# Three plain fp32 output units per feed-forward stage in place of four, and the high part of h made by ScalarE

## The chip, the cores and the metric

The kernel runs on the eight cores of one Trainium2 chip. Each core computes 64 of 512 prompt tokens (with six more ahead of them, which the convolutions look back on) and up to two of eight decode tokens; weights are not split, so every core streams all of them. The metric is the device time of one execution in microseconds (us), which is that of the slowest core.

## The reference

One inference step of a decoder trunk of two layers, all in fp32. Layer 0 mixes tokens by gated linear attention and retention, layer 1 by a short gated convolution; each mixer is followed by a normalization and a gated feed-forward block with a convolution, and another normalization:

```python
def conv_ffn(x, s_ffn, w_in, w_dw, b_dw, w_out):
    u = x @ w_in
    c, s_ffn = causal_dwconv(u, s_ffn, w_dw, b_dw)
    a, g = jnp.split(c, 2, axis=-1)
    return (jax.nn.silu(g) * a) @ w_out, s_ffn

    for layer in range(DEPTH):
        ...
        x = layer_norm(ALPHA * x + h, ln1_g[layer], ln1_b[layer])
        h, sf = conv_ffn(x, st_ffn[layer], w_ffn_in[layer], w_ffn_dw[layer], b_ffn_dw[layer], w_ffn_out[layer])
        x = layer_norm(ALPHA * x + h, ln2_g[layer], ln2_b[layer])
```

The model width is 1024, the hidden width of a feed-forward block 2816. The outputs are the tokens' new rows and the new states.

## The kernel before

**Units.** All weights come in 100 units of 1 MB (128 partitions by 2048 values), which SyncE loads in the order of use into a ring of six, later nine slots (w_raw, late_raw); a slot comes free when TensorE is through with its unit. For accuracy a unit is split: ScalarE writes its high part, rounded to fp32r (w_hi, late_hi, line 982), VectorE the rest (w_lo, late_lo, line 1189), and TensorE makes three products of it with the two parts of the other operand (lines 617 to 619). A *plain* unit (those in PLAIN) is not split: TensorE multiplies it as fp32, as it was loaded (project_plain, line 830).

**Stages.** The order of work is: the input projection and the attention mixer, its output projection, norm 0, feed-forward stage 0, norm 1, the short convolution mixer ("sc"), norm 2, feed-forward stage 1, norm 3. A feed-forward stage has eleven groups. Each takes two input units, which give 512 columns of u (rows_of), and one output unit (project or project_plain), which multiplies the 256 rows of h of the group. On TensorE the output unit of a group stands three groups behind its input units (LAG = 3), so the last three groups of output units have no input units between them.

**A group's way.** TensorE makes the rows; ScalarE copies them off PSUM (u_tok, line 1122); TensorE turns them; ScalarE scales them into u and copies the last rows (newest, lines 1143 and 1144); VectorE adds the other taps of the convolution (conv, lines 1486 to 1490); ScalarE applies silu (gate, line 1148, act_g); VectorE multiplies (hidden, line 1497) and splits h into h_hi (line 1505) and h_lo (line 1507); TensorE multiplies with the output unit. Where the output unit is plain, h is not split.

**What sets the order.** Each engine's program is written out by hand, as a loop over the groups in which steps of neighbouring groups alternate, and each engine works strictly in that order. ScalarE and VectorE split units between these steps, up to a unit that split_to names. Round i of the loops before:

```python
# ScalarE                        # VectorE
copy_rows(ROW[l] + i, 4)         hidden(l, i - 2)   # with h_hi, h_lo
gate(l, i - 2)                   conv(l, i - 1)
newest(l, i - 1)                 split_to(...)
split_to(...)
```

The two loops run two rounds beyond the last group. In rounds 9 and 10 ScalarE's limit reaches to the end of the stage, and in the first stage one unit beyond it; VectorE's goes up one unit a round from round 9 to round 11. After the loop norm(n) (from line 1435 on for VectorE) first splits one more unit, then adds the two halves of the projection to the residual (xn, line 1444) as TensorE finishes them, and normalizes.

Of the kernel before, what the change touches and what calls it, by code (L numbers as in the profile page):

```python
# [22 lines left out]
ACT = mybir.ActivationFunctionType  # L23
# [63 lines left out]
def ffn_out_units(l):  # L87

    at, out = U_FFN[l], []
    for i in range(NQ + LAG):  # L90
        at += 2 * (i < NQ)
        if i >= LAG:
            out.append(at)
            at += 1
    return out


PLAIN_GROUPS = (3, 6, 9, 10)
PLAIN = {ffn_out_units(l)[i] for l in range(DEPTH) for i in PLAIN_GROUPS}


# [22 lines left out]
def splits_up_to(n):  # L124

    return sum(m <= n for m in HI_SLOT)
# [140 lines left out]
def build(nc, x_slots, x_rows, w_low, w_units, gate_up, vecs_in, tabs_in, masks_in, gla_in, ret_in, ln_rows, ret_rows, gla_row,  # L267
# [4 lines left out]
    def sem(name):  # L272
        if name not in made:
            made[name] = ctx.enter_context(nc.semaphore(name))
        return made[name]
# [5 lines left out]
    def sb(name, shape, dt=F32, offset=None):  # L281

        n = int(np.prod(shape[1:])) * (1 if dt == U8 else 4)
        o = at[0] if offset is None else offset
        if offset is None:
            at[0] += n + -n % 64
        assert at[0] <= base + room, (name, at[0] - base - room)
        return nc.alloc_sbuf_tensor_at(name, shape, dt, offset=o)
# [5 lines left out]
    with ctx:  # L294
# [72 lines left out]
        h = sb("h", [P, NF, NT])  # L367
        last = [sb("last%d_sb" % l, [P, NU, 2 + NSAMP]) for l in range(DEPTH)]
        lastc = sb("lastc_sb", [P, KD, 2 + NSAMP])
        h_hi, h_lo = sb("h_hi", [P, NF, NT], F32R), sb("h_lo", [P, NF, NT], F32R)  # L370
# [12 lines left out]
        def cols(b, n, width=NT, rows=P):  # L383

            return ps[0:rows, b, 0:n * width].rearrange("p (n w) -> p n w", w=width)

        def vec(name, i=0, n=1):
            o, _ = VEC[name]
            return vecs[:, o + i:o + i + n]
# [35 lines left out]
        h_ready, out_done, x_ready = sem("h_ready"), sem("out_done"), sem("x_ready")  # L425
        plain_group = [i in PLAIN_GROUPS for i in range(NQ)]
        plain_group = plain_group + [False] * N_GROUPS + plain_group

        def h_splits(g):
            return plain_group[:g + 1].count(False)  # L430

        GROUP = {0: 0, "sc": NQ, 1: NQ + N_GROUPS}
# [529 lines left out]
        def _(e):  # L962
# [154 lines left out]
            def copy_rows(r, tiles):  # L1117

                e.wait_ge(rows_done, r + 1)
                if r >= 4:  # L1120
                    e.wait_ge(turned, group_of[r - 4] + 1)
                e.activation(u_tok[:, r % 4, 0:tiles * P], ps[0:NT, ROWS[r % 2], 0:tiles * P], ACT.Copy, scale=tab("is_token", NT)).then_inc(rows_copied, 1)  # L1122

            def ffn(l):
                for i in range(NQ + 2):
                    if i < NQ:
                        copy_rows(ROW[l] + i, 4)
                    if i > 1:
                        gate(l, i - 2)
                    if 0 < i <= NQ:  # L1130
                        newest(l, i - 1)
                    if i < NQ:
                        split_to(U_FFN[l] + 2 * i + max(0, i - LAG) + 1 + AHEAD + {NQ - 2: 1, NQ - 1: -1}.get(i, 0))

            def newest(l, i):

                g = GROUP[l] + i
                b = cols(TURNED[g % 2], 4)
                e.wait_ge(turned, g + 1)
                if g >= 3:  # L1140
                    e.wait_ge(sem("h_whole"), g - 2)
                for f in range(4):
                    e.activation(u[:, i % 3, f, :], b[:, f, :], ACT.Identity, bias=vec("ffn_w%d" % l, 3 * NU + 4 * i + f), scale=vec("ffn_w%d" % l, 2 * NU + 4 * i + f))  # L1143
                e.activation(last[l][:, 4 * i:4 * i + 4, :], b[:, :, W - 2:NT], ACT.Copy).then_inc(sem("last_made%d" % l), 1)

            def gate(l, i):
                e.wait_ge(sem("conv_made"), NQ * l + i + 1)
                e.activation(act_g[:, i % 2, :, :], u[:, i % 3, 2:4, :], ACT.Silu).then_inc(sem("silu_made"), 1)
# [21 lines left out]
        def _(e):  # L1170
# [10 lines left out]
            def split_to(limit):  # L1181

                while at_split[0] < min(limit, N_UNITS):
                    n = at_split[0]
                    at_split[0] += 1
                    if n in PLAIN:
                        continue
                    e.wait_ge(hi_made, splits_up_to(n))
                    e.tensor_tensor(low(n), raw(n), lead_of(n).bitcast(F32), ALU.subtract).then_inc(lo_made, 1)  # L1189
# [281 lines left out]
            def ffn(l):  # L1471
                for i in range(NQ + 2):
                    if i > 1:
                        hidden(l, i - 2)
                    if 0 < i <= NQ:
                        conv(l, i - 1)
                    split_to(U_FFN[l] + (2 * i + max(0, i - LAG) + 1 + AHEAD if i < NQ - 2 else 3 * NQ + min(0, i - NQ)))

            def conv(l, i):
                g = GROUP[l] + i  # L1480
                b, t = cols(TURNED[g % 2], 4), u[:, i % 3]
                wl = "ffn_w%d" % l

                e.wait_ge(sem("last_made%d" % l), i + 1)
                for f in range(4):
                    ins = e.scalar_tensor_tensor(t[:, f, 1:W], b[:, f, 0:W - 1], vec(wl, NU + 4 * i + f), t[:, f, 1:W], ALU.mult, ALU.add)
                e.tensor_tensor(t[:, :, W:NT], t[:, :, W:NT], past[:, l, 4 * i:4 * i + 4, :], ALU.add)
                link(ins)
                for f in range(4):
                    ins = e.scalar_tensor_tensor(t[:, f, 2:W], b[:, f, 0:W - 2], vec(wl, 4 * i + f), t[:, f, 2:W], ALU.mult, ALU.add)  # L1490
                ins.then_inc(sem("conv_made"), 1)

            def hidden(l, i):
                n = GROUP[l] + i
                e.wait_ge(sem("conv_made"), NQ * l + i + 1)
                e.wait_ge(sem("silu_made"), NQ * l + i + 1)
                e.tensor_tensor(h[:, 2 * i:2 * i + 2, :], u[:, i % 3, 0:2, :], act_g[:, i % 2, :, :], ALU.mult).then_inc(sem("h_whole"), 1)
                if not plain_group[n]:
                    parts_of_h(n, i)

            def parts_of_h(n, i):

                t = slice(2 * i, 2 * i + 2)
                e.wait_ge(sem("h_whole"), n + 1)
                e.tensor_copy(h_hi[:, t, :], h[:, t, :]).then_inc(sem("h_hi_made"), 1)
                e.wait_ge(sem("h_hi_made"), h_splits(n))
                e.tensor_tensor(h_lo[:, t, :], h[:, t, :], h_hi[:, t, :].bitcast(F32), ALU.subtract).then_inc(h_ready, 1)  # L1507

# [3 lines left out]
            for j in range(N_GROUPS):  # L1512
                g = GROUP["sc"] + j
                b, t, cj = cols(TURNED[g % 2], 6), u[:, j % 3], ch[:, j % 2]
# [178 lines left out]
```

## Time and profile before

| | |
|---|---|
| Median of 3 runs | 455.55 us (454.01, 455.55 and 479.92) |
| The profiled execution | 453.03 us |
| Span of its slowest core, from the first to the last instruction | 451.0 us |
| Spans of the other cores | 447.2 to 450.8 us |
| TensorE (PE) busy | 417.9 us (93%) |
| VectorE (DVE) busy | 350.8 us (78%) |
| ScalarE (ACT) busy | 263.3 us (58%) |
| Loaded and stored by DMA | 114.60 MB |

The profile is that of the slowest core. Its times are microseconds from the first instruction. PE is TensorE's products, PEld its weight loads, which run beside them. The recorded ends of products are modelled, and products overlap: one is recorded as 0.39 us long where the next starts 0.23 us later. So what a unit costs PE is read from one unit's start to the next one's, or from the chain of waits. In a timeline, brackets hold the idle time of the engine ahead of a row and what ended it. PEclk is the share of TensorE's full clock that was granted; 1.00 is 2.4 GHz, 0.50 is 1.2 GHz.

### The profile page before, as it was taken

Reading aid. Unit: us, or ns where it says so; the run is one execution under the profiler, and the core shown is the slowest. Engines: PE = TensorE matmul, PEld = TensorE weight load, DVE = VectorE, ACT = ScalarE, POOL = GpSimd, SP = SyncE. Lnnn points to the kernel's source line nnn. Section 1 sums busy time; section 2 is a strip of 40 time slices with the busy share of each in tenths; the row PEclk is TensorE's granted clock in tenths of the full one; section 3 lists DMA queues with packets and bytes.
Section 4 is the critical chain, followed back from the end, with each engine's and each line's share of the span. In section 5 each row is a group of like instructions: output and inputs, shape, how many; then the busy total and the mean of one; then the engine's idle time right before and its main releaser. Section 6 shows DMA issues by size and latency. Waiting matters only on the chain.

```text
span 451.0 us, 6385 instructions; the slowest of 8 cores (447.2 to 451.0 us)
## 1 busy us (share of the span) xinstructions
PE 417.9 (93%) x2434; PEld 303.0 (67%) x2434; DVE 350.8 (78%) x637; ACT 263.3 (58%) x334; POOL 28.3 (6%) x40
## 2 busy tenths in 40 slices
PE   7899598999999998999999999899978999999993
PEld 7778597999999975565556653577744666656550
DVE  1648694653761477999999886889999999999855
ACT  3546720212541545699878676567564798789640
POOL 4006100000032000100000000000000000000000
PEclk9979698999999999899999999899998999999998
DMA  7999500222600999999999999999999999999700
GB/s 212 338 335 328 167 2 1 93 95 94 203 12 9 285 312 340 345 311 332 344 345 338 344 347 345 318 323 327 347 334 328 318 318 338 335 347 344 278 8 24
DMA packets 17711, 114.60 MB, mean 254 GB/s; under 512 B 2189, under 2 KB 2453, under 8 KB 5010
## 3 DMA queue, kind: packets, MB, share of 16 engines
q1 hardware_dynamic: 16306, 109.94, 73.5%
q0 software_dynamic: 1376, 4.26, 2.9%
q8 instruction: 19, 0.31, 0.3%
q14 instruction: 10, 0.08, 0.1%
HBM read 112.35 MB, written 1.84 MB: 253 GB/s over the span
## 4 chain that ended last, share of the span: by engine, by line
PE 58%; DVE 30%; DMA 6%; issue 3%; ACT 3%; SPq 0%; DVEq 0%; ACTq 0%
PE ps L617 15%; PE ps L619 14%; PE ps L618 14%; DVE w_lo L1189 10%; DMA w_raw<-w_units 6%; DVE late_lo L1189 6%; PE ps L830 5%; DVE x_tok L1457 1%; DVE xn L1453 1%; PE ps L884 1%; DVE ln_stats L1445 1%; PE ps L891 1%; DVE xn L1444 1%; PE ps L745 1%; PE ps L916 1%
## 5 line engine op out<-in xcount | busy, mean ns | idle before, releaser
L1189 DVE TENSOR_TENSOR w_lo<-w_raw,w_hi 128x2048 fp32r<-128x2048 f32 x57 | 129.7, 2299 | 22.9 <-ACT w_hi L982 22.8
L982 ACT ACTIVATE w_hi<-w_raw 128x2048 fp32r<-128x2048 f32 x57 | 107.5, 1912 | 11.6 <-DMA w_raw<-w_units 10.6
L617 PE MATMUL ps<-w_hi,xp_hi 128*128 128x256 f32 (+1 forms) x280 | 84.8, 303 | 1.0 <-DVE w_lo L1204 1.0
L618 PE MATMUL ps<-w_hi,xp_lo 128*128 128x256 f32 (+1 forms) x280 | 81.7, 292 | 0.0
L619 PE MATMUL ps<-w_lo,xp_hi 128*128 128x256 f32 (+1 forms) x280 | 81.6, 291 | 0.0
L617 PEld LDWEIGHTS ps<-w_hi,xp_hi 128*128 128x128 f32 (+1 forms) x280 | 53.3, 190 | 4.8 <-issue 2.8
L619 PE MATMUL ps<-w_lo,x_hi 128*72 128x512 f32 (+1 forms) x148 | 55.6, 376 | 0.0
L617 PE MATMUL ps<-w_hi,x_hi 128*72 128x512 f32 (+1 forms) x136 | 52.9, 389 | 0.7 <-DVE late_lo L1189 0.7
L618 PEld LDWEIGHTS ps<-w_hi,xp_lo 128*128 128x128 f32 (+1 forms) x280 | 53.5, 191 | 0.0
L619 PEld LDWEIGHTS ps<-w_lo,xp_hi 128*128 128x128 f32 (+1 forms) x280 | 53.5, 191 | 0.0
L618 PE MATMUL ps<-w_hi,x_lo 128*72 128x512 f32 (+1 forms) x136 | 51.6, 380 | 0.0
L1122 ACT ACTIVATE u_tok<-ps,tabs 72x512 f32<-72x512 f32 (+1 forms) x30 | 19.6, 653 | 35.8 <-PE ps L619 26.8
L1189 DVE TENSOR_TENSOR late_lo<-late_raw,w_hi 128x2048 fp32r<-128x2048 f32 x14 | 31.7, 2286 | 0.0
L617 PE MATMUL ps<-late_hi,x_hi 128*72 128x512 f32 (+1 forms) x80 | 30.1, 376 | 0.0
L1033 ACT ACTIVATE v_tok<-ps 128x256 f32<-128x256 f32 x12 | 4.6, 385 | 42.9 <-PE ps L619 42.9
L618 PE MATMUL ps<-late_hi,x_lo 128*72 128x512 f32 (+1 forms) x80 | 29.6, 370 | 0.0
L617 PE MATMUL ps<-w_hi,h_hi 128*72 128x512 f32 x64 | 25.8, 403 | 3.6 <-DVE h_lo L1507 3.0
L1143 ACT ACTIVATE u<-ps,vecs 128x72 f32<-128x72 f32 x88 | 28.6, 403 | 0.0
L619 PEld LDWEIGHTS ps<-w_lo,x_hi 128*72 128x72 f32 x148 | 20.9, 141 | 11.1
L982 ACT ACTIVATE w_hi<-late_raw 128x2048 fp32r<-128x2048 f32 x14 | 26.5, 1910 | 2.7 <-DMA late_raw<-w_units 2.7
L617 PEld LDWEIGHTS ps<-w_hi,x_hi 128*72 128x72 f32 x136 | 19.2, 142 | 12.2 <-issue 2.0
L618 PEld LDWEIGHTS ps<-w_hi,x_lo 128*72 128x72 f32 x136 | 19.2, 141 | 11.0 <-issue 0.9
(253 smaller groups left out, 704.5 us busy)
## 6 DMA issues: line engine op xcount, KB each, us to landing
w_raw<-w_units SPq DMA_DIRECT2D x72, 1024.0 KB, 14.1
late_raw<-w_units SPq DMA_DIRECT2D x27, 1024.0 KB, 14.6
rows<-ln_rows POOLq DMA_DIRECT2D x8, 288.0 KB, 11.4
xp_raw<-x_slots SPq DMA_DIRECT2D x4, 512.0 KB, 9.5
w_raw<-w_units SPq DMA_DIRECT2D x2, 512.0 KB, 10.6
tabs<-tabs_in SPq DMA_DIRECT2D x1, 817.0 KB, 18.2
ret_new<-f_r POOLq DMA_DIRECT2D x1, 768.0 KB, 10.8
ss_r<-ret_in SPq DMA_DIRECT2D x1, 512.0 KB, 25.8
```

What stands on the lines that cost most here:

```text
L617: e.matmul(out, hi, wh, start=start, stop=False)
L618: e.matmul(out, lo, wh, start=False, stop=False)
L619: return e.matmul(out, hi, wl, start=False, stop=stop)
L745: mm = e.matmul(ps[:, 4, i * DV:(i + 1) * DV], kr_tok[:, c, i * RDK:(i + 1) * RDK], v, start=(c == 0 and i == 0), stop=(c == LAST), skip_g ...
L830: mm = e.matmul(ps[0:NT, ACCUM[i], :], h[:, kk + f, :], w[:, f, i * HALF:(i + 1) * HALF], start=kk + f == 0, stop=kk + f == NF - 1)
L884: e.matmul(out, x_hi[:, k, :], wh[:, k % 4, :], start=k == 0, stop=False)
L891: mm = e.matmul(out, x_lo[:, k, :], wh[:, k % 4, :], start=False, stop=False)
L982: e.activation(lead_of(n), raw(n), ACT.Copy).then_inc(hi_made, 1)
L1033: ins = e.activation(v_tok[:, v % 3, :], src, ACT.Copy)
L1122: e.activation(u_tok[:, r % 4, 0:tiles * P], ps[0:NT, ROWS[r % 2], 0:tiles * P], ACT.Copy, scale=tab("is_token", NT)).then_inc(rows_copied, 1)
L1143: e.activation(u[:, i % 3, f, :], b[:, f, :], ACT.Identity, bias=vec("ffn_w%d" % l, 3 * NU + 4 * i + f), scale=vec("ffn_w%d" % l, 2 * NU + ...
L1189: e.tensor_tensor(low(n), raw(n), lead_of(n).bitcast(F32), ALU.subtract).then_inc(lo_made, 1)
```

## The change

The plain output units of a feed-forward stage were those of groups 3, 6, 9 and 10; now they are those of groups 2, 5 and 8. The high part of h of a split group, which VectorE made right behind hidden, is now made by ScalarE, in a step of its own (lead_of_h) behind newest of the following group; VectorE makes h_lo behind the conv of the following group. In the mixer "sc" VectorE still makes both.

```diff
--- before.py
+++ after.py
@@ -95,7 +95,7 @@
     return out
 
 
-PLAIN_GROUPS = (3, 6, 9, 10)
+PLAIN_GROUPS = (2, 5, 8)
 PLAIN = {ffn_out_units(l)[i] for l in range(DEPTH) for i in PLAIN_GROUPS}
 
 
@@ -1129,6 +1129,8 @@
                         gate(l, i - 2)
                     if 0 < i <= NQ:
                         newest(l, i - 1)
+                    if i > 1:
+                        lead_of_h(l, i - 2)
                     if i < NQ:
                         split_to(U_FFN[l] + 2 * i + max(0, i - LAG) + 1 + AHEAD + {NQ - 2: 1, NQ - 1: -1}.get(i, 0))
 
@@ -1142,6 +1144,14 @@
                 for f in range(4):
                     e.activation(u[:, i % 3, f, :], b[:, f, :], ACT.Identity, bias=vec("ffn_w%d" % l, 3 * NU + 4 * i + f), scale=vec("ffn_w%d" % l, 2 * NU + 4 * i + f))
                 e.activation(last[l][:, 4 * i:4 * i + 4, :], b[:, :, W - 2:NT], ACT.Copy).then_inc(sem("last_made%d" % l), 1)
+
+            def lead_of_h(l, i):
+
+                n = GROUP[l] + i
+                if plain_group[n]:
+                    return
+                e.wait_ge(sem("h_whole"), n + 1)
+                e.activation(h_hi[:, 2 * i:2 * i + 2, :], h[:, 2 * i:2 * i + 2, :], ACT.Copy).then_inc(sem("h_hi_made"), 1)
 
             def gate(l, i):
                 e.wait_ge(sem("conv_made"), NQ * l + i + 1)
@@ -1474,6 +1484,8 @@
                         hidden(l, i - 2)
                     if 0 < i <= NQ:
                         conv(l, i - 1)
+                    if i > 1 and not plain_group[GROUP[l] + i - 2]:
+                        rest_of_h(GROUP[l] + i - 2, i - 2)
                     split_to(U_FFN[l] + (2 * i + max(0, i - LAG) + 1 + AHEAD if i < NQ - 2 else 3 * NQ + min(0, i - NQ)))
 
             def conv(l, i):
@@ -1495,14 +1507,17 @@
                 e.wait_ge(sem("conv_made"), NQ * l + i + 1)
                 e.wait_ge(sem("silu_made"), NQ * l + i + 1)
                 e.tensor_tensor(h[:, 2 * i:2 * i + 2, :], u[:, i % 3, 0:2, :], act_g[:, i % 2, :, :], ALU.mult).then_inc(sem("h_whole"), 1)
-                if not plain_group[n]:
-                    parts_of_h(n, i)
 
             def parts_of_h(n, i):
 
                 t = slice(2 * i, 2 * i + 2)
                 e.wait_ge(sem("h_whole"), n + 1)
                 e.tensor_copy(h_hi[:, t, :], h[:, t, :]).then_inc(sem("h_hi_made"), 1)
+                rest_of_h(n, i)
+
+            def rest_of_h(n, i):
+
+                t = slice(2 * i, 2 * i + 2)
                 e.wait_ge(sem("h_hi_made"), h_splits(n))
                 e.tensor_tensor(h_lo[:, t, :], h[:, t, :], h_hi[:, t, :].bitcast(F32), ALU.subtract).then_inc(h_ready, 1)
```

Line numbers grow with the change: in the rows below, newest is at 1145 and 1146 after it, act_g at 1158, w_lo at 1199, conv at 1498 to 1502, hidden at 1509 and h_lo at 1522; h_hi on ScalarE is line 1154.

ScalarE at the end of the first feed-forward stage, round 9's splits and round 10, before (late_hi and w_hi are the high parts of units, u_tok the rows copied off PSUM):

```order
L982 ACTIVATE late_hi<-late_raw 128x2048
L982 ACTIVATE w_hi<-late_raw 128x2048
L1122 ACTIVATE u_tok<-ps,tabs 72x512
L1148 ACTIVATE act_g<-u 128x144
L1143 ACTIVATE u<-ps,vecs 128x72 x4
L1144 ACTIVATE last_sb<-ps 128x16
L982 ACTIVATE w_hi<-w_raw 128x2048
```

and now:

```order
L982 ACTIVATE late_hi<-late_raw 128x2048
L982 ACTIVATE w_hi<-late_raw 128x2048
L982 ACTIVATE w_hi<-w_raw 128x2048
L1122 ACTIVATE u_tok<-ps,tabs 72x512
L1158 ACTIVATE act_g<-u 128x144
L1145 ACTIVATE u<-ps,vecs 128x72 x4
L1146 ACTIVATE last_sb<-ps 128x16
L982 ACTIVATE w_hi<-w_raw 128x2048
```

Two splits stood ahead of the copy of the last group's rows (those of output units 7 and 8); now there are three (those of 7, 9 and 10).

VectorE at the end of the second feed-forward stage, from conv of group 9 on, before (u is the convolution's sum, h the product):

```order
L1486 SCALAR_TENSOR_TENSOR u<-ps,vecs,u 128x69 x4
L1487 TENSOR_TENSOR u<-u,past 128x4x2
L1490 SCALAR_TENSOR_TENSOR u<-ps,vecs,u 128x68 x4
L1497 TENSOR_TENSOR h<-u,act_g 128x144
L1486 SCALAR_TENSOR_TENSOR u<-ps,vecs,u 128x69 x4
L1487 TENSOR_TENSOR u<-u,past 128x4x2
L1490 SCALAR_TENSOR_TENSOR u<-ps,vecs,u 128x68 x4
L1497 TENSOR_TENSOR h<-u,act_g 128x144
```

and now:

```order
L1498 SCALAR_TENSOR_TENSOR u<-ps,vecs,u 128x69 x4
L1499 TENSOR_TENSOR u<-u,past 128x4x2
L1502 SCALAR_TENSOR_TENSOR u<-ps,vecs,u 128x68 x4
L1199 TENSOR_TENSOR w_lo<-w_raw,w_hi 128x2048
L1509 TENSOR_TENSOR h<-u,act_g 128x144
L1498 SCALAR_TENSOR_TENSOR u<-ps,vecs,u 128x69 x4
L1499 TENSOR_TENSOR u<-u,past 128x4x2
L1502 SCALAR_TENSOR_TENSOR u<-ps,vecs,u 128x68 x4
L1522 TENSOR_TENSOR h_lo<-h,h_hi 128x144
L1199 TENSOR_TENSOR w_lo<-w_raw,late_hi 128x2048
L1509 TENSOR_TENSOR h<-u,act_g 128x144
L1522 TENSOR_TENSOR h_lo<-h,h_hi 128x144
```

Between conv and hidden of groups 9 and 10 there now stands a w_lo each, that of output units 9 and 10, and h_lo of group 9 stands behind conv of group 10. In the first stage the same rows stand in the same order.

VectorE at group 0 of the first stage, before:

```order
L1497 TENSOR_TENSOR h<-u,act_g 128x144
L1505 CAST h_hi<-h 128x144
L1507 TENSOR_TENSOR h_lo<-h,h_hi 128x144
L1486 SCALAR_TENSOR_TENSOR u<-ps,vecs,u 128x69 x4
L1487 TENSOR_TENSOR u<-u,past 128x4x2
L1490 SCALAR_TENSOR_TENSOR u<-ps,vecs,u 128x68 x4
L1189 TENSOR_TENSOR w_lo<-w_raw,w_hi 128x2048
```

and now:

```order
L1509 TENSOR_TENSOR h<-u,act_g 128x144
L1498 SCALAR_TENSOR_TENSOR u<-ps,vecs,u 128x69 x4
L1499 TENSOR_TENSOR u<-u,past 128x4x2
L1502 SCALAR_TENSOR_TENSOR u<-ps,vecs,u 128x68 x4
L1522 TENSOR_TENSOR h_lo<-h,h_hi 128x144
L1199 TENSOR_TENSOR w_lo<-w_raw,w_hi 128x2048
```

The cast is gone, and h_lo has moved behind the conv of the next group.

## Rows read from the trace of the kernel before

**Rows 1.** Busy us by stretch: PE, PEld, DVE, ACT, POOL, then PEclk, DMA share, GB/s.
```profile
188.00:282.50 94.50, 92.28 (x401) 53.34 (x402) 86.68 (x154) 75.32 (x106) 0.81 (x2) 1.00 1.00 339
344.80:443.60 98.80, 98.76 (x428) 57.21 (x426) 89.21 (x156) 73.70 (x106) 1.59 (x3) 0.98 0.82 275
```

**Rows 2.** Chain of waits, last stretch: start us, us, what.
```profile
433.92 0.24 PE ps L617
...
436.47 0.23 PE ps L619
436.70 6.88 PE ps L830 x16
```

**Rows 3.** Groups by line and form, whole span: count, busy us, mean ns, idle before.
```profile
L1189 DVE TENSOR_TENSOR w_lo<-w_raw,w_hi 128x2048 fp32r<-128x2048 f32 x57 | 129.7, 2299 | 22.9 <-ACT w_hi L982 22.8
L982 ACT ACTIVATE w_hi<-w_raw 128x2048 fp32r<-128x2048 f32 x57 | 107.5, 1912 | 11.6 <-DMA w_raw<-w_units 10.6 <-PE ps L619 1.0
...
L1507 DVE TENSOR_TENSOR h_lo<-h,h_hi 128x144 fp32r<-128x144 f32 x18 | 5.6, 309 | 0.6
...
L1505 DVE CAST h_hi<-h 128x144 fp32r<-128x144 f32 x18 | 4.2, 235 | 0.6
```

**Rows 4.** Timeline, output unit 0 of the first stage: start us, us, what.
```profile
203.54 1.94 ACT L982 ACTIVATE w_hi<-w_raw 128x2048 fp32r<-128x2048 f32 x1
...
205.39 0.30 DVE L1497 TENSOR_TENSOR h<-u,act_g 128x144 f32<-128x144 f32 x1
...
206.00 0.31 DVE L1507 TENSOR_TENSOR h_lo<-h,h_hi 128x144 fp32r<-128x144 f32 x1
...
206.36 0.45 PE L617 MATMUL ps<-w_hi,h_hi 128*72 128x512 f32 x1 [0.30 <-DVE h_lo L1507]
```

**Rows 5.** Timeline, output unit 0 of the second stage.
```profile
368.04 0.31 DVE L1507 TENSOR_TENSOR h_lo<-h,h_hi 128x144 fp32r<-128x144 f32 x1
...
369.31 0.43 PE L617 MATMUL ps<-w_hi,h_hi 128*72 128x512 f32 x1
```

**Rows 6.** ACT's timeline, end of the first stage.
```profile
263.95 1.92 ACT L982 ACTIVATE w_hi<-late_raw 128x2048 fp32r<-128x2048 f32 x1 [0.40 <-DMA late_raw<-w_units]
268.42 0.68 ACT L1122 ACTIVATE u_tok<-ps,tabs 72x512 f32<-72x512 f32 x1 [2.55 <-PE ps L619]
...
270.41 0.18 ACT L1144 ACTIVATE last_sb<-ps 128x16 f32<-128x16 f32 x1
272.76 1.92 ACT L982 ACTIVATE w_hi<-w_raw 128x2048 fp32r<-128x2048 f32 x1 [2.18 <-DMA w_raw<-w_units]
274.58 0.30 ACT L1148 ACTIVATE act_g<-u 128x144 f32<-128x144 f32 x1
```

**Rows 7.** DVE's timeline, end of the first stage.
```profile
276.20 0.88 DVE L1486 SCALAR_TENSOR_TENSOR u<-ps,vecs,u 128x69 f32<-128x69 f32 x4 [0.91 <-ACT last_sb L1144]
...
277.12 0.88 DVE L1490 SCALAR_TENSOR_TENSOR u<-ps,vecs,u 128x68 f32<-128x68 f32 x4
278.45 0.31 DVE L1497 TENSOR_TENSOR h<-u,act_g 128x144 f32<-128x144 f32 x1 [0.46 <-ACT act_g L1148]
278.68 2.29 DVE L1189 TENSOR_TENSOR w_lo<-w_raw,w_hi 128x2048 fp32r<-128x2048 f32 x1
...
282.51 0.68 DVE L1444 SCALAR_TENSOR_TENSOR xn<-x_tok,ps 72x512 f32<-72x512 f32 x1 [0.23 <-PE ps L830]
```

**Rows 8.** ACT's timeline, end of the second stage.
```profile
430.63 0.68 ACT L1122 ACTIVATE u_tok<-ps,tabs 72x512 f32<-72x512 f32 x1 [3.46 <-PE ps L619]
```

**Rows 9.** Busy us by stretch, around two waits of PE; columns as in rows 1.
```profile
68.70:70.70 2.00, 0.05 (x3) 0.05 (x2) 2.00 (x6) 0.00 (x0) 0.00 (x0) 1.00 0.00 0
72.30:75.70 3.40, 3.40 (x20) 3.18 (x19) 0.35 (x2) 0.09 (x1) 0.00 (x0) 0.50 0.00 0
334.00:336.50 2.50, 0.35 (x2) 0.20 (x2) 2.33 (x10) 0.81 (x1) 0.56 (x1) 1.00 0.98 344
336.50:340.00 3.50, 3.50 (x17) 2.14 (x16) 3.47 (x4) 0.00 (x0) 0.00 (x0) 1.00 1.02 360
```

## The prediction

> **What bounds the kernel now.** I read the table by stretch first. In the first feed-forward stage (188.0 to 282.5 us), TensorE (PE) is busy for 92.3 of 94.5 us, the DMA engines without a break, VectorE (DVE) 86.7 and ScalarE (ACT) 75.3; in the second (344.8 to 443.6) PE is busy for all but 0.04 us of 98.8, and the DMAs have slack [rows 1]. So the two stages are PE's, with DMA and DVE close behind in the first. Between them stand the mixer stage and norms, in which each engine waits for the one before it, so a delay at the end of a stage moves everything behind it.
>
> Second, the chain of waits at the very end. It runs through PE only: one split output unit takes twelve products from 433.92 to 436.70, which is 2.78 us, and the two plain ones behind it 6.88 together, 3.44 each [rows 2]. A plain unit is thus 0.66 us dearer on PE than a split one, and what it saves lies on ACT (w_hi, 1.91) and DVE (w_lo, 2.30; then h_hi 0.24 and h_lo 0.31) [rows 3]. Third, the timelines of ACT and DVE at the ends of both stages, since the question is what is late when the last two output units have to be split.
>
> **The change part by part.** I number the eleven groups of a stage 0 to 10; output unit i is the one that PE multiplies by h of group i.
>
> *Count of plain units.* Four become three: PE wins 0.66 us in each stage. ACT gets one w_hi more (+1.91) and eight copies h_hi; DVE gets one w_lo (+2.30) and one h_lo (+0.31) more and loses seven casts (7 x 0.24 = 1.65), so +1.0 us a stage. Over a whole stage that is hidden: DVE and ACT have 7.8 and 19.2 us idle in the first stage and 9.6 and 25.1 in the second [rows 1]. It is not hidden at the places below. Loads keep their order; SP issues each when PE is through with an older unit, so issues slip only with PE, behind a queue of loads that keeps the DMA engines full [rows 1].
>
> *h_hi on ACT.* No row shows this copy. ACT copies 16 columns in 0.18 us and 512 in 0.68, and its act_g on the same 128x144 tile takes 0.30 [rows 6]; I take 0.30. From the end of one engine's instruction to the start of the other's pass some 0.1 us: conv ends at 277.12 + 0.88 = 278.00 and hidden starts at 278.45, two such steps and an act_g of 0.30 later [rows 7]. Beside the conv of the next group, on DVE, it is hidden; but h_lo now stands behind that conv. Behind the waiting copy ACT has the next units' w_hi, for which DVE's w_lo wait: at group 0 of the first stage the next w_hi started at 203.54 and now starts when h_hi is over, 206.0, so it is done at 207.9; DVE, through conv and h_lo at 207.6, comes 0.3 us before it [rows 4]. I count that as nothing, since the plain unit 2 follows and gives DVE back a w_lo. Ends for the cost: 0.18 to 0.68 at each of the two stage ends, -0.2 to +0.8 us against my value; a gain would need a copy that is over before hidden ends, and it waits for hidden.
>
> *h_lo behind the conv.* The conv of a group takes 1.80 us (276.20 to 277.12 + 0.88), 1.71 to the next start, since an instruction that needn't wait starts 0.08 before the recorded end of the one ahead (278.45 + 0.31 against 278.68) [rows 7]. For output unit 0 of the first stage PE starts at 206.36, right after h_lo ended at 206.31. hidden ends at 205.69 there [rows 4]; with the conv between, h_lo ends at 205.6 + 1.7 + 0.3 = 207.6, and PE waits 1.3 us more. In the second stage h_lo ended at 368.35 and PE came at 369.31 [rows 5]; the cast gone and the conv ahead make it 369.7, so 0.4 us is lost there. From group 1 on PE comes some three units later and I count nothing. The 1.3 of the first stage doesn't add to the sum, since the end of that stage hangs on a landing, as follows.
>
> *The end of the first stage.* Here ACT now splits output units 9 and 10 before it copies the rows of group 10 off PSUM. Landings: ACT starts units as they land at 263.95 (unit 8) and 272.76 (the mixer's first), three units and 8.81 us apart, so unit 10 lands at some 269.8 [rows 6]. Its split ends at 271.7. The rows copy started at 268.42 before; now it starts at c = 271.65. Then step by step, by starts:
> - u of group 9 is made at c + 2.17 = 273.8 (268.42 to 270.41 + 0.18) [rows 6]; conv 9 starts 273.85, and w_lo of unit 9 behind it at 275.55;
> - hidden 9 starts behind that w_lo (2.2 later) at 277.75, conv 10 at 278.0, h_lo of 9 at 279.7, ending at 280.0. PE has done unit 8 (plain, 272.9 to 276.4) and waits 3.6 us for it;
> - w_lo of unit 10 follows (279.9), so hidden 10 starts at 282.15 and ends at 282.45; h_hi on ACT to 282.85, h_lo to 283.25;
> - PE does unit 9 from 280.0 to 282.8 and unit 10 from 283.3 to 286.3; DVE does the w_lo for the mixer's first unit from 283.2 to 285.5, the first half of the norm, and starts the second at 286.8. Before, it started at 282.51 [rows 7].
>
> So +4.3 us. Before, the plain units 9 and 10 needed neither w_lo nor h_lo, and the chain from the rows copy was rows, u, conv, act_g, hidden alone.
>
> *The end of the second stage.* Landings are early there, so c = 430.63 [rows 8] plus the 0.4 from above = 431.05. The same steps: conv 9 at 433.25, w_lo 9 at 434.95, hidden 9 at 437.2, conv 10 at 437.4, h_lo 9 done at 439.4, w_lo 10 from 439.35, hidden 10 done at 441.85, h_lo 10 at 442.65. PE: unit 10 from 442.7, over at 445.7 where it was at 443.58 [rows 2]. So +2.1 us, the 0.66 that PE wins and the 0.4 that it lost at the start within it.
>
> *Clock.* The new waits leave PE idle for 3.6 us ahead of unit 9 in the first stage and 1.9 in the second. The trace has two like them. From 68.7 PE is idle for 1.95 us, and then the granted clock is 0.50 (the lower level, 1.2 GHz) for 3.4 us from 72.3; from 334.0 it is busy 0.35 of 2.5 us, and the clock stays at 1.00 [rows 9]. At half rate 3.4 us of products cost 1.7 more. I take 1.0 us in all: the longer wait most often brings it, the shorter sometimes, and part of it falls on time in which PE waits anyway. Ends: 0 and 3.4.
>
> A rule speaks against the change here. The Trainium skill (TensorE: Matmul & The Clock Gate, What's actually happening) says that the array's clock is at half by default, that work releases it and that idling brings it back to half. By that rule alone both ends would pay, 3.4 us in place of my 1.0; the trace agrees at 68.7 and doesn't at 334.0.
>
> **Sum.** Against the profiled execution, 453.03 us: 4.3 + 2.1 + 1.0 = +7.4, so 460.4. The two undisturbed runs shown are 454.01 and 455.55, 1.0 and 2.5 above it (the median shown is 455.55); on the lower one I forecast 461.5 us, 1.5% slower. About 2% is what a measurement of this kernel can tell from no change.
>
> **The rivals.**
> - *The ends are covered.* If DVE made the w_lo of units 9 and 10 while it waits for ACT, before hidden 9 and 10, only PE's 2 x 0.66 would be left: 451.7, in runs 452.7. For it: DVE has idle time enough over the stage [rows 1]. Against it: an engine works in its written order, and there each of these w_lo stands between a conv and the next hidden.
> - *The first end like the second.* If unit 10 lands some 3 us earlier against PE's rows than on this core, the rows copy is not held up, and the first end costs 2.1, too, with 0.5 for the w_lo that stands ahead of the norm: 453.03 + 2.1 + 0.5 + 2.1 + 1.0 = 458.7, in runs 459.7. For it: the wait on this landing is the DMA's, and other cores may stand better. Against it: the DMA engines are full all through this stage [rows 1].
> - *The clock decides: slower by over 2%.* Half rate for 3.4 us at both ends, and the 1.3 of output unit 0 in the first stage not swallowed by the landing: 453.03 + 4.3 + 2.1 + 3.4 + 1.3 = 464.1, in runs 465.2, 2.5% over the lower run. It decides where the idle time before unit 9 is long enough in both stages. For it: 3.6 us is longer than the idle time that brought the half clock at 68.7. Against it: 334.0 [rows 9], and a landing that doesn't move.
>
> **How the numbers follow.** Chances: the forecast 0.58, the first end like the second 0.13, the ends covered 0.12, the clock 0.17. Range 456.5 to 465.0: it holds the forecast, the second rival, the bounds of the copy (-0.2, +0.8) and of the clock (-1.0, +2.4), and leaves out the covered ends and half of the slow case. Faster by over 2% would need 445 us, more than all the PE time saved: 0.01. Slower by over 2% (463 or more): 0.17 and a little of the forecast, 0.18. The rest, 0.81, within 2%.
>
> **What would show it.** Right: in each stage's end a PE wait for h_lo ahead of output units 9 and 10, some 3.6 and 0.5 us in the first and 1.9 and 0.4 in the second; the rows copy of group 10 right behind three w_hi in the first stage and some 3 us later than before; a plain unit fewer and 24 more split products; the mixer stage as long as before. Wrong: no PE wait at the ends (the covered rival), the rows copy of the first stage released by PE (the second), or the groups in the middle of a stage further apart than before, which would mean that ACT's wait for h holds up the weight splits, which I cost at nothing.

## The result and the profile after

The changed kernel takes 1.012 times the time of the kernel before (95% interval 1.008 to 1.016), some 5.5 us on 454.5; its profiled execution took 460.07 us, with a span of 458.0 us on core 6. The forecast was 461.5 us, put down as 1.5% slower. Executions in which one die's clock was lowered (two of the four timed here, 478 and 480 us), and cores so slowed, are left out of all ratios and stage lengths below.

Stage by stage (first product of a stage to the end of its last, median of the eight cores) the time goes to the two feed-forward stages: the first is 105.80 us long where it was 101.43, the second 100.73 where it was 98.74. The norms are as long as before and the mixer stage is 0.6 us shorter.

The two stages in the table by stretch, on core 6 (columns as in [rows 1]):

```profile
188.00:286.50 98.50, 93.02 (x405) 54.71 (x406) 87.61 (x149) 78.85 (x115) 0.85 (x2) 0.98 1.00 338
348.50:449.30 100.80, 97.86 (x431) 57.51 (x431) 90.08 (x151) 77.97 (x116) 1.59 (x3) 0.98 0.77 259
```

Before, PE was idle for 2.2 us in the first stretch and 0.04 in the second [rows 1]; now for 5.5 and 2.9. PE's own timeline shows where it waits: first at the end of the first stage, then at the end of the second.

```profile
272.19 3.60 PE L830 MATMUL ps<-late_raw,h 128*72 128x512 f32 x8
279.14 0.70 PE L617 MATMUL ps<-w_hi,h_hi 128*72 128x512 f32 x1 [3.35 <-DVE h_lo L1522]
...
439.41 3.60 PE L830 MATMUL ps<-w_raw,h 128*72 128x512 f32 x8
444.67 0.46 PE L617 MATMUL ps<-w_hi,h_hi 128*72 128x512 f32 x1 [1.66 <-DVE h_lo L1522]
```

Both waits are for h_lo of group 9, ahead of output unit 9 and behind plain unit 8. Before, units 9 and 10 were plain, and in the second stage PE ran through them without a wait [rows 2]. What h_lo waited for is seen in ACT's timeline at the end of the first stage, against [rows 6]:

```profile
268.97 1.92 ACT L982 ACTIVATE w_hi<-w_raw 128x2048 fp32r<-128x2048 f32 x1 [1.17 <-DMA w_raw<-w_units]
270.79 0.67 ACT L1122 ACTIVATE u_tok<-ps,tabs 72x512 f32<-72x512 f32 x1
...
272.82 1.91 ACT L982 ACTIVATE w_hi<-w_raw 128x2048 fp32r<-128x2048 f32 x1
274.79 0.32 ACT L1158 ACTIVATE act_g<-u 128x144 f32<-128x144 f32 x1
...
277.21 0.32 ACT L1154 ACTIVATE h_hi<-h 128x144 fp32r<-128x144 f32 x1 [0.81 <-DVE h L1509]
```

The rows copy (L1122) now has no wait of its own: it starts when the split of unit 10 is over, which waited for the unit's landing. PE had the rows ready at 269.0. DVE's timeline goes on from there, against [rows 7]:

```profile
272.97 0.88 DVE L1498 SCALAR_TENSOR_TENSOR u<-ps,vecs,u 128x69 f32<-128x69 f32 x4 [0.89 <-ACT last_sb L1146]
...
274.68 2.28 DVE L1199 TENSOR_TENSOR late_lo<-late_raw,w_hi 128x2048 fp32r<-128x2048 f32 x1
276.88 0.30 DVE L1509 TENSOR_TENSOR h<-u,act_g 128x144 f32<-128x144 f32 x1
277.09 0.87 DVE L1498 SCALAR_TENSOR_TENSOR u<-ps,vecs,u 128x69 f32<-128x69 f32 x4
...
278.79 0.30 DVE L1522 TENSOR_TENSOR h_lo<-h,h_hi 128x144 fp32r<-128x144 f32 x1
279.01 2.28 DVE L1199 TENSOR_TENSOR w_lo<-w_raw,w_hi 128x2048 fp32r<-128x2048 f32 x1
...
285.17 0.68 DVE L1454 SCALAR_TENSOR_TENSOR xn<-x_tok,ps 72x512 f32<-72x512 f32 x1 [0.77 <-PE ps L619]
```

conv 9, w_lo of unit 9, hidden 9, conv 10 and h_lo of 9 stand in one row without a gap; PE starts unit 9 at 279.14, right behind h_lo's end at 279.09. hidden 9 could have started some 1.7 us earlier, if the w_lo had not been ahead of it: its act_g was over at 275.1. After the wait the granted clock is at its lower level, by the windows:

```profile
279.10:282.50 3.40, 3.36 (x8) 1.97 (x9) 3.01 (x4) 1.09 (x3) 0.00 (x0) 0.50 1.03 388
```

so unit 9 takes 4.5 us here in place of 3.0 from its first start to its last end. This comes on seven of eight cores in the first stage, with waits from 2.4 to 3.35 us; on the eighth (core 1, wait 2.33) it does not come, nor on any core in the second stage.

Output unit 0, first and second stage, on DVE's timeline, against [rows 4, 5]:

```profile
207.34 0.30 DVE L1522 TENSOR_TENSOR h_lo<-h,h_hi 128x144 fp32r<-128x144 f32 x1
...
374.57 0.30 DVE L1522 TENSOR_TENSOR h_lo<-h,h_hi 128x144 fp32r<-128x144 f32 x1
```

Counted from the start of their stage (180.43 and 350.05 on this core, 180.45 and 344.83 on the core of [rows 4, 5]) both come 1.3 to 1.4 us later than before. From the start of one product to the start of the next, 1.83 us pass ahead of this unit in the first stage (0.4 to 0.5 before), and 0.42 in the second on five cores (0.03 on six before); on the other three, where the clock had not fallen at the norm and PE came earlier, 1.83.

Some 0.7 of the 1.3 us comes back in the first stage. Before, PE waited there for the w_lo of unit 2, which is plain now (PE's timeline before, core 3):

```profile
224.22 0.42 PE L617 MATMUL ps<-w_hi,h_hi 128*72 128x512 f32 x1 [0.55 <-DVE w_lo L1189]
```

At units 3, 4, 6 and 7 the first stage is thus 0.6 us late (median of the cores), and not 1.3.

### The profile page after: what moved, and what is told of

It reads as the page before. It is cut to its first block, busy times and chain, and to the rows that moved or that the text cites. A ratio compares the mean times of both kernels' runs of the same rounds, so it can differ in the third digit from the quotient of the medians.

```text
span 458.0 us, 6411 instructions; the slowest of 8 cores (451.9 to 458.0 us)
## 1 busy us (share of the span) xinstructions
PE 421.1 (92%) x2442; PEld 305.9 (67%) x2442; DVE 352.6 (77%) x627; ACT 270.2 (59%) x352; POOL 28.3 (6%) x40
## 4 chain that ended last, share of the span: by engine, by line
PE 54%; DVE 33%; DMA 5%; issue 3%; ACT 3%; SPq 0%; DVEq 0%; ACTq 0%
PE ps L617 15%; PE ps L618 14%; PE ps L619 14%; DVE w_lo L1199 12%; DMA w_raw<-w_units 5%; DVE late_lo L1199 5%; PE ps L830 3%; DVE u L1502 1%; DVE u L1498 1%; DVE x_tok L1467 1%; DVE xn L1463 1%; DVE ln_stats L1455 1%; DVE xn L1454 1%; ACT w_hi L982 1%; PE ps L745 1%
## 5 line engine op out<-in xcount | busy, mean ns | idle before, releaser
L1199 DVE TENSOR_TENSOR w_lo<-w_raw,w_hi 128x2048 fp32r<-128x2048 f32 x56 | 127.5, 2299 | 22.7 <-ACT w_hi L982 22.6
L982 ACT ACTIVATE w_hi<-w_raw 128x2048 fp32r<-128x2048 f32 x56 | 105.1, 1909 | 6.2 <-DMA w_raw<-w_units 6.2
L617 PE MATMUL ps<-w_hi,x_hi 128*72 128x512 f32 (+1 forms) x156 | 59.1, 379 | 0.9 <-DVE late_lo L1199 0.9
L618 PE MATMUL ps<-w_hi,x_lo 128*72 128x512 f32 (+1 forms) x156 | 57.7, 370 | 0.0
L1122 ACT ACTIVATE u_tok<-ps,tabs 72x512 f32<-72x512 f32 (+1 forms) x30 | 19.6, 653 | 34.1 <-PE ps L619 25.0
L1199 DVE TENSOR_TENSOR late_lo<-late_raw,w_hi 128x2048 fp32r<-128x2048 f32 x16 | 36.2, 2286 | 2.5 <-ACT w_hi L982 2.5
L982 ACT ACTIVATE w_hi<-late_raw 128x2048 fp32r<-128x2048 f32 x16 | 30.1, 1907 | 1.2 <-DMA late_raw<-w_units 1.2
L617 PEld LDWEIGHTS ps<-w_hi,x_hi 128*72 128x72 f32 x156 | 22.1, 141 | 12.8 <-issue 2.2
L618 PEld LDWEIGHTS ps<-w_hi,x_lo 128*72 128x72 f32 x156 | 22.0, 141 | 11.4 <-issue 0.9
L619 PE MATMUL ps<-late_lo,x_hi 128*72 128x512 f32 (+1 forms) x68 | 25.9, 381 | 0.0
L618 PE MATMUL ps<-w_hi,h_lo 128*72 128x512 f32 x60 | 24.9, 416 | 0.0
```

Of the source, the lines that this page charges most:

```text
L617: e.matmul(out, hi, wh, start=start, stop=False)
L618: e.matmul(out, lo, wh, start=False, stop=False)
L619: return e.matmul(out, hi, wl, start=False, stop=stop)
L982: e.activation(lead_of(n), raw(n), ACT.Copy).then_inc(hi_made, 1)
```

## The experiments

The theory: the loss lies at the two stage ends, where the splits of output units 9 and 10 stand in the chain rows, u, conv, act_g, hidden; the half clock after PE's wait adds to it. The rivals: the move of h_hi to ACT carries it, or the clock alone does.

All stage lengths here are medians over the cores; the ratio is against the kernel before.

| kernel | plain groups | h_hi by | first stage | second stage | ratio (95%) |
|---|---|---|---|---|---|
| before | 3 6 9 10 | DVE | 101.43 | 98.74 | 1 |
| changed | 2 5 8 | ACT | 105.80 | 100.73 | 1.012 (1.008-1.016) |
| act_only | 3 6 9 10 | ACT | 102.72 | 100.31 | 1.005 (1.001-1.008) |
| units_only | 2 5 8 | DVE | 104.69 | 100.67 | 1.012 (1.007-1.017) |
| ends_plain | 2 5 9 10 | ACT | 102.71 | 100.37 | 1.003 (1.000-1.005) |
| early_low | 2 5 8 | DVE | 103.76 | 99.01 | 1.006 (1.002-1.010) |
| late_split | 2 5 8 | DVE | 101.61 | 99.12 | 1.001 (0.998-1.004) |
| fill_wait | 2 5 8 | ACT | 104.65 | 100.73 | 1.011 (1.005-1.016) |
| more_split | 6 9 10 | DVE | 101.87 | 99.52 | 1.002 (0.999-1.005) |
| last_two | 9 10 | DVE | 102.32 | 99.98 | 1.006 (1.003-1.009) |
| act_mid | 3 6 9 10 | ACT, 1 to 7 | 101.25 | 98.74 | 1.001 (0.998-1.004) |
| act_mid_4 | 4 9 10 | ACT, 1 to 7 | 100.69 | 98.29 | 0.999 (0.996-1.003) |
| act_mid_5 | 5 9 10 | ACT, 1 to 7 | 101.24 | 98.88 | 1.001 (0.999-1.003) |
| middle_4 | 4 9 10 | DVE | 101.28 | 98.39 | 0.998 (0.996-1.001) |

The lengths of act_only are those of cores 0, 1, 4 and 5, those of last_two of all cores but 2 and 3.

**The two halves of the change, each alone.** act_only is the changed kernel with

```diff
-PLAIN_GROUPS = (2, 5, 8)
+PLAIN_GROUPS = (3, 6, 9, 10)
```

> The changed kernel with the old plain units (groups 3, 6, 9, 10): only h_hi moves to ScalarE and h_lo behind the conv. Theory (the loss lies at the stage ends, in the splits of output units 9 and 10): the ends are as before, output unit 0 waits some 1.3 us longer in the first stage, which the landings swallow, and 0.4 in the second; -0.3 to +1.0 us against the kernel before. Rival (the move of h_hi and h_lo carries the loss): +4 to +5.5 us.

units_only is the kernel before with `PLAIN_GROUPS = (2, 5, 8)`.

> The kernel before with plain groups 2, 5 and 8: VectorE still makes h_hi and h_lo at once. Theory: both ends still wait for the w_lo of units 9 and 10; +3.3 in the first stage (h_lo of group 9 is made some 1.7 us earlier, so TensorE waits less before unit 9 and the clock may stay up), +1.8 in the second; +4 to +5 us against the kernel before. Rival (the move of h_hi carries the loss): -1.3 to +0.5 us, the products that TensorE saves.

ends_plain is the changed kernel with `PLAIN_GROUPS = (2, 5, 9, 10)`.

> The changed kernel with plain groups 2, 5, 9 and 10: h_hi on ScalarE stays, the last two output units are plain again, the other two plain ones stand one earlier. Theory: like the first kernel of this set, -0.3 to +1.0 us against the kernel before. Rival (the places of the plain units in the middle matter): +2 us or more.

units_only loses all that the change loses (+5.5 us, interval 3.3 to 7.6; 3.3 in the first stage and 1.9 in the second, as expected): the choice of units carries it, and the rival falls. ends_plain stands beside act_only, stage for stage, so where the plain units stand in the middle does not matter between these two. But act_only is not free either: +2.1 us (0.6 to 3.6), 1.3 in the first stage and 1.6 in the second, where the theory had 0 and 0.4. In the first stage 0.6 is left of what output unit 0 lost, so the landings did not swallow it, and the wait at unit 8 shown next adds 1.2; some 0.5 goes against that, by which the kernel before waited ahead of unit 9. Of the 1.6 output unit 0 has 0.4, as expected; the rest is one wait ahead of output unit 8, 1.2 us more than before from product to product, on PE's timeline of core 5:

```profile
431.91 0.42 PE L916 MATMUL ps<-tabs,u_tok 72*128 72x72 f32 x4
433.31 0.45 PE L617 MATMUL ps<-w_hi,h_hi 128*72 128x512 f32 x1 [0.98 <-DVE h_lo L1522]
```

and on DVE's:

```profile
430.05 0.31 DVE L1509 TENSOR_TENSOR h<-u,act_g 128x144 f32<-128x144 f32 x1 [1.52 <-ACT act_g L1158]
431.25 0.88 DVE L1498 SCALAR_TENSOR_TENSOR u<-ps,vecs,u 128x69 f32<-128x69 f32 x4 [0.89 <-ACT last_sb L1146]
...
432.96 0.30 DVE L1522 TENSOR_TENSOR h_lo<-h,h_hi 128x144 fp32r<-128x144 f32 x1
```

h of group 8 is there at 430.4 and its h_lo at 433.3: conv 9, which itself waits 0.89 us for its rows, stands between. In the changed kernel unit 8 is plain and needs no h_lo, so this cost is covered there; the halves don't add up.

The second stage on core 5 shows it unit by unit (end of each output unit, counted from the stage's start, against before; us):

| output unit | act_only | units_only | changed | more_split | late_split |
|---|---|---|---|---|---|
| 0 | +0.40 | +0.01 | +0.35 | 0.00 | +0.01 |
| 2 | +0.40 | +0.66 | +1.01 | 0.00 | +0.66 |
| 3 | +0.40 | +0.03 | +0.38 | -0.30 | +0.03 |
| 5 | +0.40 | +0.70 | +1.04 | +0.78 | +0.70 |
| 7 | +0.40 | +0.05 | +0.39 | +0.78 | +0.05 |
| 8 | +1.58 | +0.70 | +1.05 | +0.78 | +0.70 |
| 9 | +1.58 | +0.60 | +2.27 | +0.78 | +0.73 |
| 10 | +1.58 | +1.94 | +1.97 | +0.78 | +0.39 |

Through unit 7 the changed kernel is late by output unit 0's 0.4 alone (units 2 and 5 show 0.66 more, since a plain unit stands one group earlier than before); all else is lost at units 8 to 10.

**What holds the ends.** early_low is units_only with DVE's w_lo of units 9 and 10 one round earlier:

```diff
-split_to(U_FFN[l] + (2 * i + max(0, i - LAG) + 1 + AHEAD if i < NQ - 2 else 3 * NQ + min(0, i - NQ)))
+split_to(U_FFN[l] + (2 * i + max(0, i - LAG) + 1 + AHEAD if i < NQ - 2 else 3 * NQ + min(0, i + 1 - NQ)))
```

> Plain groups 2, 5 and 8 and h_hi on VectorE as in the second kernel of this set, and VectorE makes the w_lo of output units 9 and 10 one round earlier each (unit 9's while it waits ahead of hidden 8, unit 10's ahead of hidden 9). Theory: the chain loses one w_lo of 2.3 us at each end; h_lo of group 10 comes 2.5 to 3 us earlier in the first stage and 1.6 in the second; +0.5 to +2 us against the kernel before, 3 to 4 below the second kernel of this set. Rival (at the first end it is the rows copy behind the landing of unit 10, not the w_lo): the first end stays 2.4 us late, +2.5 to +4.

late_split is early_low with ACT's split of unit 10 behind the rows copy of group 10, and that of the mixer's first unit a round later:

```diff
-                    if i < NQ:
-                        split_to(U_FFN[l] + 2 * i + max(0, i - LAG) + 1 + AHEAD + {NQ - 2: 1, NQ - 1: -1}.get(i, 0))
+                    if i <= NQ:
+                        split_to(U_FFN[l] + min(2 * i + max(0, i - LAG) + 1 + AHEAD + {NQ - 1: -2}.get(i, 0), 3 * NQ + 1))
```

> Plain groups 2, 5 and 8, h_hi on VectorE, the w_lo of units 9 and 10 one round earlier, and now ScalarE splits unit 10 behind the rows copy of group 10 and the mixer's first unit a round later still. Theory (the 2.3 us that were left at the first end are the rows copy held up by unit 10's landing): the rows copy starts some 1.7 us earlier, TensorE's wait of 2.05 us ahead of unit 9 falls to under 0.7, and the first stage is 1.4 to 1.9 us shorter than with the w_lo moved alone; +0.5 to +1.3 us against the kernel before. Rival (something else holds the first end, such as VectorE's round): the wait ahead of unit 9 stays near 2 us, +2.5 us or more.

Against units_only, from which both are made, the second end was the w_lo: early_low gives 1.7 us back of 1.9. At the first end it gave back 0.9 only, and the expectation of 2.5 to 3 us failed: that stage stays 2.3 us late and the kernel 2.7 us slower than before, much as the rival had it. late_split gives another 2.15. The trace says why. In the changed kernel the rows copy of group 10 starts 1.82 us behind the start of unit 10's split, which waits for the landing, on every core (medians 90.1 and 88.3 us from the stage's start), with PE's rows ready at 88.6; in late_split the copy starts at 88.1, with PE's rows ready at 87.3. On ACT's timeline of late_split, core 6, the split of unit 9 stands ahead of the copy and that of unit 10 behind it:

```profile
262.75 1.91 ACT L982 ACTIVATE w_hi<-late_raw 128x2048 fp32r<-128x2048 f32 x1 [2.89 <-DMA late_raw<-w_units]
264.57 0.67 ACT L1122 ACTIVATE u_tok<-ps,tabs 72x512 f32<-72x512 f32 x1
...
266.60 1.92 ACT L982 ACTIVATE w_hi<-w_raw 128x2048 fp32r<-128x2048 f32 x1
```

PE's wait ahead of unit 9 on core 6 in early_low:

```profile
274.54 0.46 PE L617 MATMUL ps<-w_hi,h_hi 128*72 128x512 f32 x1 [2.05 <-DVE h_lo L1507]
```

and in late_split:

```profile
271.99 0.45 PE L617 MATMUL ps<-w_hi,h_hi 128*72 128x512 f32 x1 [0.90 <-DVE h_lo L1507]
```

The wait does not fall under 0.7 on the median core (0.5 to 1.1), since on six of eight cores the copy starts as the split of unit 9 ends. The time followed all the same: late_split, with three plain units, is level with before. So the loss at the ends is made of two orders on two engines, w_lo ahead of hidden on DVE and unit 10's split ahead of the rows copy on ACT. This is shown with h_hi on DVE; with h_hi on ACT the two orders were not turned.

**The clock.** fill_wait is the changed kernel with twelve products on PE, into a PSUM bank that is free there, whose result is not used (keep_warm takes the bank as an argument):

```diff
                         g = GROUP[l] + i - LAG
+                        if (l, i) == (0, NQ + 1):
+                            keep_warm(NORMED[0])
                         if plain_group[g]:
```

> The changed kernel with twelve matmul rows (six of 128x256, 2.75 us, results unused) on TensorE ahead of output unit 9 of the first stage, in the 3.35 us in which it waits for h_lo of group 9. Theory (half the clock after that wait costs about a microsecond): no half clock there, unit 9 in 2.8 us in place of 4.5, the end then hangs on h_lo of group 10, which is made 0.8 us after unit 9 would end; the first stage 1.0 to 1.4 us shorter than in the changed kernel, +4 to +4.5 us against the kernel before. Rival (the clock costs nothing, since the wait for h_lo of group 10 ends last): no difference from the changed kernel, +5.5 us.

The half clock in unit 9 is gone on all eight cores, and the first stage is 1.15 us shorter, as the theory had it. In the whole time, 1.011 (1.005 to 1.016) against 1.012 (1.008 to 1.016), a gain of a microsecond could not be told from none, so what became of it is read from the traces. The windows of core 5 (columns as in [rows 1]), of the changed kernel:

```profile
279.00:283.00 4.00, 4.00 (x10) 2.13 (x9) 2.84 (x4) 3.64 (x3) 0.00 (x0) 0.50 0.99 345
291.00:295.00 4.00, 4.00 (x19) 2.46 (x18) 3.58 (x3) 4.00 (x3) 0.74 (x2) 1.00 0.78 166
```

and of fill_wait:

```profile
279.00:283.00 4.00, 3.27 (x14) 1.62 (x12) 3.61 (x9) 0.80 (x3) 0.00 (x0) 1.00 1.00 324
291.00:295.00 4.00, 3.48 (x12) 2.26 (x13) 3.09 (x4) 2.70 (x3) 1.03 (x2) 0.57 0.92 322
```

The half clock came back 11 us later, at the start of the mixer stage, where PE waits for the norm: on six of eight cores, in the changed kernel on two. There it costs about what was won: first stage, norm and mixer stage together are 161.5 us (104.65 + 5.57 + 51.27) against 161.2 (105.80 + 5.22 + 50.19); by the means over the cores it is 161.5 against 161.8. Over the five kernels with plain groups 2, 5 and 8 the clock fell at the first stage's end on 12 of 40 cores; 3 of these 12 fell again at the norm, and 21 of the 28 others. That is a count over kernels that differ, and no rule: in seven kernels whose units 9 and 10 are plain (all such but act_only and last_two) no core fell at the end, and at the norm 22 of 56 did.

**Is there room for one plain unit fewer in the middle?** more_split and last_two are the kernel before with `PLAIN_GROUPS = (6, 9, 10)` and `(9, 10)`.

> The kernel before with plain groups 6, 9 and 10: one plain unit fewer in the middle of each stage, none touched at the end, h_hi on VectorE. Theory (in the middle VectorE and ScalarE have room for one more split unit): the 0.66 us that TensorE saves is seen in the second stage, in the first it may go into waiting for landings; -1.3 to -0.5 us. Rival (no room: a plain unit fewer costs wherever it stands): +1 us or more, with TensorE waiting for w_lo or h_lo behind unit 3.

> The kernel before with plain groups 9 and 10 alone: two plain units fewer in the middle. Theory: twice the saving of the kernel with groups 6, 9 and 10, -1.3 us in the second stage and 0 to -1.3 in the first; -2.6 to -1.0 us, if VectorE, which has 9.6 us idle in the second stage and 7.8 in the first and takes on 5.2 more, can place them. Rival (no room): +1 us or more.

The theory fell, and with it a reason that the prediction gave. The second stage is 0.8 and 1.2 us longer. In more_split PE gains 0.30 at unit 3 and loses 1.1 at units 4 and 5, by its timeline on core 6:

```profile
394.50 0.42 PE L617 MATMUL ps<-w_hi,h_hi 128*72 128x512 f32 x1 [0.17 <-DVE late_lo L1189]
...
403.63 0.42 PE L617 MATMUL ps<-w_hi,h_hi 128*72 128x512 f32 x1 [0.36 <-DVE w_lo L1189]
...
412.76 0.43 PE L617 MATMUL ps<-late_hi,h_hi 128*72 128x512 f32 x1 [0.38 <-DVE w_lo L1189]
```

The distance of 9.13 us is DVE's own for a group of three split units: its hidden steps there start at 398.67 and 407.80. The kernel before, cut finer than in [rows 1], shows that DVE was full already in the middle of the stage (core 6, columns as there):

```profile
364.00:388.00 24.00, 24.00 (x114) 14.95 (x113) 23.79 (x44) 21.57 (x34) 0.00 (x0) 1.00 0.99 340
388.00:408.00 20.00, 20.00 (x87) 11.43 (x86) 19.86 (x41) 15.65 (x22) 0.00 (x0) 1.00 1.00 344
408.00:441.00 33.00, 33.00 (x136) 17.69 (x134) 24.57 (x54) 18.94 (x34) 0.56 (x1) 1.00 0.50 175
```

Of 44 us it is busy for 43.65; the idle time of the stage lies nearly all in its last third.

**The move of h_hi where it costs nothing.** act_mid is the kernel with the old plain groups in which ACT makes h_hi for groups 1 to 7 and DVE at once for the others; act_mid_4 and act_mid_5 have `PLAIN_GROUPS = (4, 9, 10)` and `(5, 9, 10)` besides, and middle_4 is the kernel before with `(4, 9, 10)`.

```diff
+BY_SCALAR = range(1, 8)
...
-                if plain_group[n]:
+                if plain_group[n] or i not in BY_SCALAR:
                     return
...
+                if i not in BY_SCALAR and not plain_group[n]:
+                    parts_of_h(n, i)
```

> The old plain groups 3, 6, 9 and 10, and h_hi by ScalarE (h_lo behind the conv) for groups 1 to 7 alone; groups 0 and 8 as in the kernel before. Theory (of the move, only output unit 0 and the unit at the stage's end feel it: 0.4 and 1.2 us in the second stage): both stages as long as before, -0.5 to +0.5 us. Rival (the copy costs in the middle too, where ScalarE's wait for h holds up the weight splits): the second stage over 0.4 us longer, +1 us or more.

> As the first kernel of this set with plain groups 4, 9 and 10. Theory (VectorE is full in the first two thirds of a stage, 9.13 us for a group of three split units against TensorE's 9.0; without the cast some 8.9): four split units in a row ahead of plain unit 4 and four behind it leave no wait for w_lo, the second stage is 0.5 to 0.7 us shorter than before, the first 0 to 0.7; -1.3 to -0.3 us. Rival (any plain unit fewer starves TensorE): the second stage as long as before or longer, 0 to +1 us.

> As the first kernel of this set with plain groups 5, 9 and 10, so five split units in a row ahead of the plain one. Theory: the 0.24 us a group that VectorE is spared make up for most of the 0.6 us that TensorE waited for w_lo at unit 4 in the kernel with plain groups 6, 9 and 10; second stage 0.3 to 0.7 us shorter than before, -1.3 to 0 us. Rival (as above): TensorE waits ahead of unit 4, 0 to +1 us.

> The kernel before, h_hi on VectorE throughout, with plain groups 4, 9 and 10. Theory: VectorE's backlog costs TensorE 0.3 to 0.4 us ahead of units 3 and 8 where a plain unit fewer would save 0.66; second stage 0 to 0.4 us shorter than before, 0.2 to 0.4 longer than with h_hi on ScalarE in the middle; -0.8 to +0.3 us. Rival (VectorE is no bound there and the loss of the kernel with plain groups 6, 9 and 10 was that of six units in a row alone): the same stage lengths as with h_hi on ScalarE in the middle.

act_mid is as expected: the second stage is as long as before to the hundredth. So all of act_only's cost sits at groups 0 and 8. act_mid_4 has the shortest stages of all (0.45 us less in the second, 0.7 in the first), a little less than expected, and middle_4 comes within 0.1 us of it in the second: that DVE is spared the cast is worth no more than this there, and middle_4's rival came nearer than the theory, which wanted 0.2 to 0.4. In the first stage 0.6 us lies between the two, with middle_4's cores spread from 100.7 to 102.0; what makes it was not tested. act_mid_5 missed: its second stage is 0.14 us longer than before. Of act_mid_4 and middle_4 neither can be told from the kernel before in time, and no version was found that beats it measurably.

## Why the prediction came out as it did

- *The end of the second stage*, +2.1 forecast: +1.99. The waits were 1.66 us ahead of unit 9 and 0.1 to 0.15 ahead of unit 10, for 1.9 and 0.4 forecast.
- *Output unit 0*: 1.3 and 0.4 forecast, 1.3 and 0.4 found. In the first stage PE's rows of group 10 were ready 0.6 us later than before, the rest having come back at unit 2, which the sum does not have. On ACT the split of unit 10, which waits for the landing, still ended after that, at 90.1 against 88.6, so the 0.6 was swallowed, as said.
- *The end of the first stage*, +4.3 forecast without the clock: 4.37 with it, and 3.2 without, by the 1.15 us that fill_wait took away. That 4.37 meets 4.3 is luck: c was too late by as much as the clock added. From c, the start of the rows copy, the chain held: h_lo of group 9 was started 8.00 us after it on core 6, where the sum has 8.05. The term that was mis-sized is c itself, the landing of unit 10, which I estimated from landings around it: from the stage's start 89.35 us on core 3, measured 88.3 on the median core (87.5 on core 3, 89.4 on core 5). c thus slipped 2.1 us and not 3.2. The half-us wait ahead of unit 10 was hidden by the slow unit 9; in fill_wait, with unit 9 at the full clock, it is 0.15 at most. The landing and the clock together spread the cores: the first stage is 103.8 us long on core 1, where the clock did not fall, and 108.2 on core 5, where it was low for 6.8 us.
- *Clock*, +1.0 forecast: the half clock came on seven of eight cores at the first end, at the second on none. By the Trainium skill (TensorE: Matmul & The Clock Gate, What's actually happening) idling brings the clock back to half. The trace agrees at the first end on those seven cores (2.4 to 3.35 us idle) and not at the second (1.66). What I missed is that the fall at the stage's end need not be paid on top: in these kernels a core that has it mostly goes without the one at the norm (3 of 12 against 21 of 28); why stays open. fill_wait took the fall away and won next to nothing over the stages up to the mixer's end, and against the kernel before the mixer stage is 0.6 us shorter on the median. By these traces the clock's net share is near nothing where I had 1.0.
- *"Hidden over a whole stage"*: the place was right for this change, the reason was not. Of DVE's idle time in the second stage (9.6 us on core 3, 9.1 on core 6) 8.4 us lie in its last third on core 6; before that it has next to none. Units 2, 5 and 8 leave two split units between plain ones, and DVE keeps up, as the flat +0.4 through unit 7 shows. Six split units in a row cost 0.8.
- *h_lo behind the conv*, nothing from group 1 on: true of groups 1 to 7 (act_mid), wrong of group 8, where it costs 1.2 us; the change is spared that, since its unit 8 is plain.

The sum was +7.4 us and the measurement is +5.5 (3.8 to 7.1): the landing (1.1) and the clock (1.0) are the two terms that were too dear. The profiled executions alone, 453.03 and 460.07 us, lie 7.0 apart, next to the 7.4; that too is luck, since on the slowest core (6) the clock fell again at the norm and once more in the mixer stage, which with norm 2 took 58.4 us there, 2.6 more than on the median core. And 461.5 us is 1.65% above the 454.01 it starts from, not 1.5%. The rival "the ends are covered" fell by the waits, "the clock decides" by the second end, where it did not fall, and by what came back at the norm. "The first end like the second" was right in part: the landing came earlier than on my core, by one us and not three.

## What to carry to other kernels

Where an engine works in a written order, price a moved step by what stands ahead of the next hand-off at the end of a stage, not by the engine's idle time over the stage; cut the busy time into thirds before calling anything hidden. A step that waits for a transfer should not stand ahead of one whose input is there: two orders of this kind made up nearly all of this loss, and turning them, with h_hi back on DVE, gave it back. And before paying for a warm clock, look at whether the next wait lowers it anyway.

## What the runs showed of the hardware

Filling PE's wait at 276 us with 2.75 us of products kept the clock at its full level there and was followed by the lower level at the norm, 11 us later, on six of eight cores (two of eight without the filling). The copy of a 128x144 tile to h_hi takes ACT 0.33 us (0.30 estimated), and DVE's cast of the same tile 0.23.
